# Cached keys cast by GpSimd and turned in bfloat16, and a quarter of a depthwise convolution made on TensorE

### Which function is being tuned?

```python
u = ga * jax.nn.sigmoid(gg)
c, buf_new = causal_dwconv(u, conv_buf, conv_w, conv_b)   # y[t, ch] = b[ch] + sum_j w[j, ch] * u[t - 30 + j, ch]
c = jax.nn.silu(layernorm(c, ln_g, ln_b))
y = jnp.concatenate([oa, c], axis=-1) @ w_out
```

```python
s = jnp.einsum('bqhd,bqjhd->bqhj', qb, kv_sel[:, :, :, 0]).astype(jnp.float32) + bias_hj[None, None]
p = jnp.exp(s - lse[..., None])
o = jnp.einsum('bqhj,bqjhd->bqhd', p.astype(qb.dtype), kv_sel[:, :, :, 1])
```

### What was edited?

Convolution: for the prompts VectorE makes three of the four channel blocks. The last is made by TensorE: for each tap ScalarE writes a 128 by 128 float32 diagonal matrix of that tap's weights (three buffers in turn), and TensorE multiplies it with the shifted 512 columns and adds up 31 products in one PSUM bank that is held through the head loop, two after each head. ScalarE then copies the bank out with the bias. VectorE's taps between heads go from four to three.

Cache loop: GpSimd casts the keys to bfloat16 as it does the values, TensorE turns the bfloat16 copy into half a bank, and the staging buffer is free again as soon as GpSimd has cast both. The cast values have two buffers.

```diff
+def pe_taps(N, pe, g, js):
+    B = N.ev["P"]
+    pe.wait_ge(N["dve_even"], ("u", "P", g, 3))
+    pe.wait_ge(N["act_even"], ("ub", g))
+    for j in js:
+        pe.wait_ge(N["act_even"], ("diag", g, j))
+        pe.e.matmul(N.tap_bank[:, 0:512], lhsT=B.diag[j % 3][:], rhs=B.ub[:, 3, j:j + 512], start=(j == 0), stop=(j == 30),
+                    skip_group_check=True).then_inc(*N["pe_even"].up(("ptap", g, j)))
...
+def act_diag(N, act, g, js):
+    B = N.ev["P"]
+    for j in js:
+        if j >= 3:
+            act.wait_ge(N["pe_even"], ("ptap", g, j - 3))
+        act.e.activation(out=B.diag[j % 3][:], in_=N.ident[:], func=AF.Copy, scale=N.cbp[:, 3, j:j + 1]).then_inc(*N["act_even"].up(("diag", g, j)))
...
@@ pe_even, in the loop over heads, prompts only
+            pe_taps(N, pe, g, range(2 * n, min(2 * n + 2, 31)))
...
@@ act_even, in the loop over heads, prompts only
+            act_diag(N, act, g, range(3 + 2 * n, min(5 + 2 * n, 31)))
...
@@ act_even, after the loop over heads
+    if isP:
+        act.wait_ge(N["pe_even"], ("ptap", g, 30))
+        act.e.activation(out=B.cc[:, 3, :], in_=N.bank(("taps", g))[:], func=AF.Identity, bias=N.cbp[:, 3, 31:32], scale=1.0).then_inc(
+            *N.frees(("taps", g), "act_even", ("cc", kind, g, 3)))
...
@@ ConvTaps.emit
-        while self.n < min(upto, 124):
-            j, c = self.n // 4, self.n % 4
+        nc = 3 if kind == "P" else 4
+        while self.n < min(upto * nc // 4, 31 * nc):
+            j, c = self.n // nc, self.n % nc
...
@@ sp_odd, the loads of the cache
             if b:
-                sp.wait_ge(N["pe_odd"], ("ct", b - 1, 8))
                 sp.wait_ge(N["pool_odd"], ("vca", b - 1))
...
             if b:
-                sp.wait_ge(N["pe_odd"], ("ct", b - 1, 22))
                 sp.wait_ge(N["pool_odd"], ("vcb", b - 1))
...
@@ pool_odd
             pool.wait_ge(N["ld_ca"], (b, 1))
             if b:
-                pool.wait_ge(N["pe_odd"], ("cpv", b - 1))
-            pool.e.tensor_copy(out=B.vc[:, 0:5, :], in_=B.cst[:, 0:5, 256:512]).then_inc(*up(("vca", b)))
+                pool.wait_ge(N["pe_odd"], ("ct", b - 1, 8))
+            pool.e.tensor_copy(out=B.kc[:, 0:5, :], in_=B.cst[:, 0:5, 0:256]).then_inc(*up(("kca", b)))
+            if b >= 2:
+                pool.wait_ge(N["pe_odd"], ("cpv", b - 2))
+            pool.e.tensor_copy(out=B.vc[b % 2][:, 0:5, :], in_=B.cst[:, 0:5, 256:512]).then_inc(*up(("vca", b)))
             pool.wait_ge(N["ld_cb"], b)
-            pool.e.tensor_copy(out=B.vc[:, 5:13, :], in_=B.cst[:, 5:13, 256:512]).then_inc(*up(("vcb", b)))
+            if b:
+                pool.wait_ge(N["pe_odd"], ("ct", b - 1, 22))
+            pool.e.tensor_copy(out=B.kc[:, 5:13, :], in_=B.cst[:, 5:13, 0:256]).then_inc(*up(("kcb", b)))
+            pool.e.tensor_copy(out=B.vc[b % 2][:, 5:13, :], in_=B.cst[:, 5:13, 256:512]).then_inc(*up(("vcb", b)))
...
@@ pe_cache_turn
-            mm = pe.e.transpose(out=ps[:, j * 128:(j + 1) * 128], in_=B.cst[:, tl, hp * 128:(hp + 1) * 128], identity=N.ident[:])
+            mm = pe.e.transpose(out=half_bank(ps)[:, j * 128:(j + 1) * 128], in_=B.kc[:, tl, hp * 128:(hp + 1) * 128], identity=B.identb[:])
```

More of the change, by code:

```diff
@@ L344, in load_tensors @@
     B.sqo, B.rs, B.tmp = A.buf("ev_P_sqo", [128, 512], BF16), A.buf("ev_P_rs", [128, 512]), A.buf("ev_P_tmp", [128, 512])
+    B.diag = [A.buf("ev_P_diag%d" % i, [128, 128]) for i in range(3)]
     N.ev["S"] = B = Bufs()
@@ L399, in load_tensors @@
             A.pos = end
-            B.vc, B.kTc = A.buf("od_S_vc", [128, 13, 256], BF16), A.buf("od_S_kTc", [128, 26, 128], BF16)
+            B.vc, B.kTc = [A.buf("od_S_vc0", [128, 13, 256], BF16)], A.buf("od_S_kTc", [128, 26, 128], BF16)
+            K = Arena(nc, keys, mark)
+            B.vc.append(K.buf("od_S_vc1", [128, 13, 256], BF16))
+            B.kc, B.identb = K.buf("od_S_kc", [128, 13, 256], BF16), K.buf("od_S_identb", [128, 128], BF16)
             B.ptsum, B.kTn, B.vnew = A.buf("od_S_ptsum", [128, 32]), A.buf("od_S_kTn", [128, 6, 128], BF16), A.buf("od_S_vnew", [128, 3, 256], BF16)
@@ L1314, in pe_even @@
     heads = even_heads(kind)
+    if isP:
+        held = N.hold(1)
+        N.tap_bank, freed = N.claim(("taps", g), held[0])
+        pe_wait_bank(pe, N, freed)
     pe_even_scores(N, pe, kind, g, 0, 0)
@@ L1351, in pe_even @@
                             rhs=B.vexp[h % 2][:, 4 * blk:4 * blk + 4, :].rearrange("p i v -> p (i v)"), start=True, stop=True).then_inc(*up(("S", h, blk)))
+    if isP:
+        N.release(held)
     if (kind, g) == ("P", 3):
@@ L1461, in act_even @@
             *N.frees(key, "act_even", key))
+    if isP:
+        act_diag(N, act, g, range(3))
     for n, (t, h) in enumerate(even_heads(kind)):
@@ L1495, in act_even @@
     for c in range(4):
-        act.wait_ge(N["dve_even"], ("cc", kind, g, c))
+        act.wait_ge(N["act_even" if isP and c == 3 else "dve_even"], ("cc", kind, g, c))
         act.e.copy(out=B.ccb[:, c, :], in_=B.cc[:, c, :]).then_inc(*up(("ln1", kind, g, c)))
@@ L2064, in pool_odd @@
     else:
+        wait_border(N, pool, place)
+        pool.e.tensor_copy(out=B.identb[:], in_=N.ident[:]).then_inc(*up("identb"))
         for b in range(16):
@@ L2194, with half_bank @@
 CT = ((0, 4), (4, 4), (8, 2), (10, 4), (14, 4), (18, 4), (22, 4))
+def half_bank(ps):
+    return ps[:, 0:256].bitcast(BF16)
 def pe_cache_turn(N, pe, b, groups):
@@ L2215, in pe_cache_values @@
         for tl in range(13):
-            pe.e.matmul(num[:, 8 * b:8 * b + 8], lhsT=B.vc[:, tl, h * 64:(h + 1) * 64], rhs=ptv[:, h, 8 * tl:8 * tl + 8],
+            pe.e.matmul(num[:, 8 * b:8 * b + 8], lhsT=B.vc[b % 2][:, tl, h * 64:(h + 1) * 64], rhs=ptv[:, h, 8 * tl:8 * tl + 8],
                         start=False, stop=True, skip_group_check=True)
@@ L2227, in pe_cache @@
     for b in range(16):
-        pe.wait_ge(N["ld_ca"], (b, 1))
+        pe.wait_ge(N["pool_odd"], "identb")
+        pe.wait_ge(N["pool_odd"], ("kca", b))
         pe_cache_turn(N, pe, b, CT[:3])
@@ L2231, in pe_cache @@
             pe_cache_values(N, pe, accs, b - 1)
-        pe.wait_ge(N["ld_cb"], b)
+        pe.wait_ge(N["pool_odd"], ("kcb", b))
         pe_cache_turn(N, pe, b, CT[3:])
@@ L2330, in act_cache @@
             act.wait_ge(N["pe_odd"], ("ct", b, j0))
-            act.e.copy(out=B.kTc[:, j0:j0 + n, :], in_=N.bank(("ct", b, j0))[:, 0:n * 128].rearrange("p (j k) -> p j k", k=128)).then_inc(
+            act.e.copy(out=B.kTc[:, j0:j0 + n, :], in_=half_bank(N.bank(("ct", b, j0)))[:, 0:n * 128].rearrange("p (j k) -> p j k", k=128)).then_inc(
                 *N.frees(("ct", b, j0), "act_odd", ("ct", b, j0)))
@@ L2423, in dve_cache @@
             dve.wait_ge(N["pe_odd"], ("ct", b, j0))
-            dve.e.tensor_copy(out=B.kTc[:, j0:j0 + n, :], in_=N.bank(("ct", b, j0))[:, 0:n * 128].rearrange("p (j k) -> p j k", k=128)).then_inc(
+            dve.e.tensor_copy(out=B.kTc[:, j0:j0 + n, :], in_=half_bank(N.bank(("ct", b, j0)))[:, 0:n * 128].rearrange("p (j k) -> p j k", k=128)).then_inc(
                 *N.frees(("ct", b, j0), "dve_odd", ("ct", b, j0)))
```

### What did one profiled run look like?

The page is one execution under the profiler, slowest core; times in us unless marked ns, Lnnn a source line. Parts: engine busy times, 40 slices in busy tenths (PEclk is TensorE's granted clock), DMA queues, the critical chain, the costliest instruction groups (busy, mean ns, idle before and its releaser), DMA issues.

```text
span 2860.9 us, 41638 instructions; the slowest of 8 cores (2831.1 to 2860.9 us)
## 1 busy us (share of the span) xinstructions
PE 2065.9 (72%) x12721; PEld 1118.7 (39%) x12721; DVE 1708.8 (60%) x2933; ACT 1325.7 (46%) x2683; POOL 451.1 (16%) x855
## 2 busy tenths in 40 slices
PE   4537269999376998955634399979585467799985
PEld 2213124445143444332213144456353266654444
DVE  1885939692434958486884785954524332265955
ACT  2244247573344757425343285754333321166844
POOL 3010002230000313010000031320101022222322
PEclk9758569999586999966757599989585656689997
DMA  9999943899740547473554167656465766656776
GB/s 157 178 126 147 141 60 145 175 209 190 97 118 30 175 160 228 169 181 81 133 113 147 54 207 210 224 205 218 80 183 95 186 251 255 257 190 212 218 216 217
DMA packets 134387, 474.74 MB, mean 166 GB/s; under 512 B 15795, under 2 KB 77533, under 8 KB 102787
## 3 DMA queue, kind: packets, MB, share of 16 engines
q1 hardware_dynamic: 68123, 314.74, 34.5%
q0 software_dynamic: 63024, 151.83, 30.0%
q10 hardware_dynamic: 3024, 5.51, 0.6%
HBM read 501.31 MB, written 156.33 MB: 230 GB/s over the span
## 4 chain that ended last, share of the span: by engine, by line
PE 42%; DVE 20%; DMA 15%; issue 12%; ACT 5%; SPq 4%; DVEq 1%; POOL 1%; ACTq 0%; POOLq 0%
PE ps L1128 15%; PE ps L1751 10%; DMA wslot<-wsc 5%; DVE ffn_P_c0t L1897 4%; DMA od_S_cst<-c 4%; PE ps L1146 4%; DVE ffn_P_act L1906 2%; DMA tile<-xp 2%; PE ps L2204 2%; DVE yT_P L1083 2%; DVE ev_P_cc L1536 2%; PE ps L998 1%; PE ps L2086 1%; DVE hT L1047 1%; PE ps L1286 1%
## 5 line engine op out<-in xcount | busy, mean ns | idle before, releaser
L1128 PE MATMUL ps<-hT,wslot 128*128 128x512 bf16 (+1 forms) x4760 | 919.2, 356 | 88.8 <-DMA wslot<-wsc 38.6
L1128 PEld LDWEIGHTS ps<-hT,wslot 128*128 128x128 bf16 x4760 | 443.5, 102 | 550.6 <-issue 116.6
L1536 DVE SCALAR_TENSOR_TENSOR ev_P_cc<-ev_P_ub,cbp,ev_P_cc 128x512 f32<-128x512 f32 x480 | 326.3, 746 | 0.5
L1860 ACT ACTIVATE ffn_P_c0t<-ps,ffnp 128x512 f32<-128x512 f32 x352 | 277.2, 788 | 90.3 <-DVE ffn_P_act L1906 90.1
L1751 PE MATMUL ps<-ffn_P_act,wslot 128*128 128x512 bf16 x1408 | 317.1, 382 | 0.3
L1900 DVE SCALAR_TENSOR_TENSOR ffn_P_c0t<-ffn_P_up,ffnp,ffn_P_c0t 128x512 f32<-128x512 f32 x352 | 264.4, 751 | 38.0 <-DVE ffn_P_c0t L1897 1.8
L1083 DVE TENSOR_TENSOR yT_P<-yT_P,rstd_post 128x512 f32<-128x512 f32 x128 | 86.8, 689 | 308.1 <-ACT rstd_post L1033 308.1
L1897 DVE SCALAR_TENSOR_TENSOR ffn_P_c0t<-ffn_P_up,ffnp,ffn_P_c0t 128x512 f32<-128x512 f32 x352 | 262.6, 746 | 5.2 <-ACT ffn_P_c0t L1860 4.8
L1857 ACT COPY ffn_P_up<-ps 128x512 f32<-128x512 f32 x352 | 206.5, 587 | 8.7 <-PE ps L1128 8.7
L1751 PEld LDWEIGHTS ps<-ffn_P_act,wslot 128*128 128x128 bf16 x1408 | 138.2, 98 | 168.3 <-issue 7.1
L1708 POOL COPY ffn_P_up<-hal 128x4 f32<-128x4 f32 x176 | 88.2, 501 | 535.1 <-ACT sq L1160 377.3
(11 more groups left out here) (334 smaller groups left out, 2892.3 us busy)
## 6 DMA issues: line engine op xcount, KB each, us to landing
wslot<-wsc SPq DMA_DIRECT2D x205, 1024.0 KB, 7.6
s_kv<-c POOLq DMA_DIRECT2D x128, 510.0 KB, 9.6
od_S_cst<-c SPq DMA_DIRECT2D x16, 2048.0 KB, 9.9
wsc<-w_up POOLq DMA_DIRECT2D x20, 1024.0 KB, 122.5
od_S_cst<-c SPq DMA_DIRECT2D x16, 1024.0 KB, 6.4
s_kv<-c POOLq DMA_DIRECT2D x32, 504.0 KB, 8.8
wslot<-wsc SPq DMA_DIRECT2D x20, 768.0 KB, 8.8
wslot<-wsc SPq DMA_DIRECT2D x25, 512.0 KB, 7.1
```

Of the source, the lines that this page charges most:

```text
L1128: mm = pe.e.matmul(ps[0:M, 0:T], lhsT=w[:, k, col0:col0 + M], rhs=N.hT[:, k, 0:T], start=(k == 0), stop=(k == 7))
L1536: ins = dve.e.scalar_tensor_tensor(out=cc, in0=uj, scalar=N.cbp[:, c, j:j + 1], in1=cc, op0=ALU.mult, op1=ALU.add)
L1860: act.e.activation(out=cd, in_=psv, func=AF.Identity, bias=N.ffnp[:, ch, prow + 3:prow + 4], scale=N.ffnp[:, ch, prow + 2:prow + 3]).then_inc(
```

### How fast was the old version?

| What | Value |
|---|---|
| time, median of 3 runs (lowest to highest) | 2906.95 us (2873.33 to 3000.31) |
| the profiled execution: its own time; its span | 2862.53 us; 2860.9 us |
| busy, share of the span: TensorE, VectorE, ScalarE, GpSimd | 72%, 60%, 46%, 16% |
| VectorE busy in 104 to 161 us (head loop of prompt group 0) | 55.57 of 57 us |
| TensorE busy and its granted clock in the same stretch | 20.66 us, 0.60 of full speed |
| granted clock in 1240 to 1285 us and in 1440 to 1485 us (inside the head loops of groups 2 and 3) | 0.50 |
| DMA share and rate in 2300 to 2510 us (the cache loop) | 0.69, 256 GB/s |
| TensorE busy in the same stretch | 153.39 of 210 us |

### What did the forecast say?

VectorE was taken to set the even stages' pace, with waits for tables and tiles limiting some gains. From 2907 us, 37 us for groups 0 to 3 and 10 us for the cache loop were subtracted: 2860 us, range 2810 to 2905 us.

### What happened to the run time?

The kernel now needs 0.7% less time.

The changed kernel took 2853.3 us in the median of 10 runs (lowest 2839.7 us), the kernel before, run again beside it, 2866.4 us (lowest 2861.4 us, 10 runs). The ratio is 0.993 (95% interval 0.991 to 0.995): about 20 us, 0.7%, faster. The predicted time of 2860 us is 7 us from the measured one, but it had been counted down from 2907 us; the gain was to be 47 us and is 20 us.

The account below looks back on a forecast made before the run.

Parts of the forecast that it names:

- A quarter of the taps off VectorE gives at best 16 us a stage: Four prompt even stages: 31 taps fewer each, 21 us, of which 11 us in the head loop and 5 us after count.
- The products hold TensorE at the full clock: Head loops of the even stages: float32 products follow wide projections that ran at full clock, so were expected to hold it.
- The feared outcome of 2930 us: Head loops: clock stays at 0.50, heads take 4.1 instead of 3.25 us, time ends near 2930 us; no separate chance given.
- Two products of 0.86 us and 0.5 us of other work fit inside a head of 2.6 us: TensorE in the head loops: two products, 1.7 us, plus 0.5 us fit a head falling from 3.25 to 2.6 us.
- Group 1 gains 2 us, on top of group 0's 12: Prompt even stages: group 0 gains 12 us; group 1 only 2, as it waits until 389 us for position tables.
- Groups 2 and 3 gain 8 and 15 us: Prompt even stages: group 2 gains 8 us, since it waits 21 us for an input tile; group 3 gains 15.
- The cache loop gains 0.6 us a sequence, 10 us in all: Sample's cache loop, 13.4 us a sequence: early load starts during the late part's flight, saving about 0.6 us each, 10 us.

### Why was the prediction right or wrong?

The forecast was 2860 us (2810 to 2905) with a change within 2% as likeliest; the changed kernel took 2853.3 us, and 0.993 of the kernel before. The time and the direction were right, the gain was not: 47 us were forecast, about 20 us came. That the time came within 7 us was luck: the kernel before, measured again, took 2866.4 us rather than the 2907 us that the sum began with, and this hid the missing gain.

**The main cause of the small gain:** the head loops of the convolution's stages became faster, and then waited for transfers that landed little earlier: the last position table at 386 instead of 389 us, with a stage that had begun 12 us sooner, and the samples' input tile 9 us sooner, with a head loop that stood there 13 us sooner. Both loads went out 13 us earlier, but took 9 and 4 us longer to land (core 0). Shown by taking the waits away: with the old cache rows' copies queued behind the next input tiles, the change gains 20.1 us in groups 2 and 3 instead of 4.1; with the work on the position tables put one stage later, it gains 16.2 us in group 1 instead of losing 10.9.

- *A quarter of the taps off VectorE gives at best 16 us a stage.* Right in size: group 0 gained 12.6 us, as forecast (12), group 1 16.2 us once the tables were out of its way. VectorE's taps fell from 326.3 to 246.3 us.
- *The products hold TensorE at the full clock.* Right. The granted clock in the head loops rose from 0.50 to 0.60 up to 1.00, and in group 3 it fell to 0.50, with the two products of a head at 3.64 instead of 1.98 us, after a wait of 9.24 us for a tile. The feared outcome of 2930 us did not come. The page TensorE: Matmul & The Clock Gate of the Trainium skill (Part 1, What's actually happening) says that activity releases the throttle, and this trace agrees: TensorE was busy 20.66 of 57 us at 0.60 in group 0's head loop before, and is busy 45.06 of 46 us at 1.00 now.
- *Two products of 0.86 us and 0.5 us of other work fit inside a head of 2.6 us.* Right in its outcome, mis-sized in two terms: the pair of products takes 1.91 us, not 1.7, since some 0.2 us go at the changes between bfloat16 and float32, and the rest takes 0.66 us, not 0.5; the sum of 2.57 us is TensorE's whole time (45.06 of 46 us busy). The 0.86 us for one product was measured again, but the row given for it (the products ps<-tp,Jrev, 856 ns) doesn't say it: 856 ns is the mean of 16 records at both clock levels, and a product is two records. In the trace of the kernel before, these records start 0.43 us apart at the full clock, 0.86 us a product, so the figure held, by luck as far as that row goes. Nothing was left for group 2, where TensorE also turns outputs, and its heads took 3.0 us.
- *Group 1 gains 2 us, on top of group 0's 12.* Wrong, and the largest miss in one step. The wait for the tables was seen, but it was taken as a limit on group 1 alone. The last table landed at about 386 us in the changed kernel and 389 us in the one before (core 0), though its load had gone out 13 us earlier; so group 1 gave back what group 0 had gained, 10.9 of 12.6 us.
- *Groups 2 and 3 gain 8 and 15 us.* Wrong: 0.6 and 3.4 us. The tile wait was priced only at the stage's end in group 2. In group 3 it had cost little, 5.6 us from head to head where 3.2 is the rule, and was passed over; with faster heads it became 13 us before the thirteenth head. The load went out 13 us earlier and took 4 us longer to land. With the copies of old cache rows queued behind the tiles in both kernels, the change is worth 8.4 and 11.8 us in the two groups, near what had been forecast.
- *The cache loop gains 0.6 us a sequence, 10 us in all, since two GpSimd casts of 3.8 us stand in for turns of 3.3 us and the early load starts sooner, so that the late one lands sooner.* Right in mechanism: in the mean of the 8 cores a sequence takes 12.98 instead of 13.57 us, and the late load lands 9.15 instead of 9.67 us after its issue. Of the 10 us, 7.5 us show in the loop's stretch, 7.9 us with the cache's part alone. The changed kernel's chain is exactly two casts, 3.75 us, and a transfer of 8 to 10 us.

What stays open: 6 us of the 20 lie in stretches that neither part touches, where cores of one kernel differ by up to 17 us; and why the table's and the tile's loads took longer once they went out earlier was not tested.

### What carries over to other kernels?

Before adding up what a faster engine saves, look for each later wait on a transfer and ask what starts that transfer and what stands ahead of it in its queue. An earlier issue is no earlier landing: here two loads issued 13 us sooner landed 3 and 9 us sooner. A wait whose end hardly moves takes back the gains of all stages before it, not only its own. A wait of 5 us at the pace of today is no small thing if the pace is what you change. And when work moves onto an engine, sum its whole period at the new pace: at 100% any extra duty, here 0.5 us of turns, sets the pace.

### What did the runs show of the hardware?

- A float32 product of 128 x 128 by 512 columns stands as two records, which start 0.43 us apart at the full clock and 0.85 us at the 0.50 level: 0.86 and 1.7 us a product. Two in a row among bfloat16 products of 0.16 us took 1.91 us, some 0.2 us more than that pace. The weight loads of 186 to 190 ns (about 101 ns in bfloat16) didn't slow it.
- Two casts from one buffer, begun within 0.1 us on VectorE and GpSimd, barely overlapped: GpSimd's cast of 2048 float32 a partition to bfloat16 took 1.90 us alone and 2.89 us beside a VectorE cast of 1.23 us. The Trainium skill (SBUF — State Buffer, Who interferes with whom) says that the two engines share a port pair, which a VectorE cast in a two-port mode can hold for a whole instruction while the other blocks; the extra 0.99 us agree with that.
- Queuing the 20 copies of half a megabyte of each of groups 2 and 3 behind the loads of the next input tiles, instead of among the heads, shortened the two stretches of the kernel before by 12.6 us and its time by 21 us (ratio 0.9927), with no engine's work changed.
- The load of the samples' input tile, queued among these copies, landed 13.3 us after its issue where a head with its copy took 3.2 us, and 18.6 us after it where a head took 2.6 us (means of the 8 cores). What made it longer was not separated.
